# Hybrid attention and state-space layer: matrix steps, squares and weight copies in another order

### What is the reference?

```python
h = rms_norm(x, norm1_g)
proj = h @ w_in                                   # q | k | v | u | gates
attn_out, k_state, v_state = attend(q, k, v, sinks)    # window of 128, rope, sinks
ssm_out, hr, hi = s5_branch(u, h0_re, h0_im, ...)      # 32 groups of 16 channels, 64 complex states each
merged = (jax.nn.sigmoid(gates[..., :D_MODEL]) * (attn_out @ w_branch_attn)
          + jax.nn.sigmoid(gates[..., D_MODEL:]) * (ssm_out @ w_branch_ssm))
x = x + merged @ w_out
h2 = rms_norm(x, norm2_g)
x = x + (jax.nn.silu(h2 @ w_ffn_gate) * (h2 @ w_ffn_up)) @ w_ffn_down
# inside s5_branch: bu = bb @ u, an associative scan over positions,
# y = Re(C h) + D u, z = gelu(y), out = z * sigmoid(z @ w_glu + b_glu)
```

### What was edited?

The matrix steps K 0 to 2 move to x steps 26, 29 and 32, the B steps two x steps earlier. The squares of a tile are taken three steps ahead instead of two, with a fifth buffer for their sums. VectorE copies one tile less (16 to 22), and forms the block-diagonal factors later. GpSimd waits for `TT` before it issues the x and qkv loads, then issues copies 8 to 15 without pacing and 16 to 19 with it. In the second block, copies 20 to 27 stand ahead of the attention, 28 to 33 between its blocks, 34 to 39 behind it, and the last ten one slot earlier.

```diff
-        ON_DVE = range(15, 23)
+        ON_DVE = range(16, 23)
...
-            if x in (11, 15, 19, 23):
-                order.append(("B", (11, 15, 19, 23).index(x)))
+            if x in (9, 13, 17, 21):
+                order.append(("B", (9, 13, 17, 21).index(x)))
...
-            if x in (29, 32):
-                order.append(("K", (29, 32).index(x)))
+            if x in (26, 29, 32):
+                order.append(("K", (26, 29, 32).index(x)))
...
-        order += [("V", 1, 0), ("K", 2), ("V", 1, 1), ("K", 3), ("V", 1, 2), ("V", 1, 3)]
+        order += [("V", 1, 0), ("K", 3), ("V", 1, 1), ("V", 1, 2), ("V", 1, 3)]
...
-            squares(0); squares(1)
+            squares(0); squares(1); squares(2)
...
-                    if x + 2 <= SMP:
-                        squares(x + 2)
+                    if x + 3 <= SMP:
+                        squares(x + 3)
...
             e.wait_ge(S["kd_out"], 16)
+            e.wait_ge(S["tt_in"], 128)
             for j in range(4):
                 e.dma_start(out=xs_f[j], in_=xo[j * 128:j * 128 + 128, :].rearrange("(c s) d -> s c d", s=16)).then_inc(S["xa_in%d" % j], 16)
             e.dma_start(out=wqk, in_=w_qkv).then_inc(S["wqk_in"], 16)
-            e.wait_ge(S["tt_in"], 128)
-            for n in range(8, 22, 2):
-                paced_casts(e, n)
+            for n in range(8, 16):
+                cast(e, n)
+            paced_casts(e, 16); paced_casts(e, 18)
...
-        LATE_CASTS = [(36, 38), (40, 42), (44, 46), (48,)]
+        LATE_CASTS = [(40, 42), (44, 46), (48,), ()]
...
-            paced_casts(e, 22)
+            paced_casts(e, 20); paced_casts(e, 22)
+            paced_casts(e, 24); paced_casts(e, 26)
             e.wait_ge(S["kwin_f"], mk["kwin_smp"])
...
             for j in range(4):
                 row_norm(j, 0)
                 row_norm(j, 1)
-                paced_casts(e, 24 + 2 * j)
+                if j == 0:
+                    e.wait_ge(S["smp_kv"], 32)
+                    e.dma_start(out=KSb[127:128, :, :], in_=kws_o[:, 127:128, :].rearrange("b j e -> j b e")).then_inc(S["smp_ld"], 16)
+                    e.dma_start(out=VSb[127:128, :, :], in_=vws_o[:, 127:128, :].rearrange("b j e -> j b e")).then_inc(S["smp_ld"], 16)
+                else:
+                    paced_casts(e, 26 + 2 * j)
...
-            paced_casts(e, 32); paced_casts(e, 34)
+            paced_casts(e, 34); paced_casts(e, 36); paced_casts(e, 38)
```

More of the change, by code:

```diff
@@ L243, in build @@
         at_junk = apos["o"]
-        junk = carve([128, D], BF16); ssv = [carve([128, 1]) for _ in range(4)]
+        junk = carve([128, D], BF16); ssv = [carve([128, 1]) for _ in range(5)]
         lamr = carve([128, 16]); lami = carve([128, 16]); ldt = carve([128, 16])
@@ L484, in root_inverse @@
                 rows = rows_of(x)
-                ss = ssv[x % 4]
+                ss = ssv[x % 5]
                 e.wait_ge(S["rms"], x + 1)
@@ L728, in ssm_dve @@
             phasor_start()
-            b_diag()
             root_inverse(6)
             e.wait_ge(S["phasor0"], 2)
-            for n in (1, 2, 4):
+            root_inverse(7)
+            for n in (1, 2):
                 phasor_half(n, 0); phasor_half(n, 1)
-            root_inverse(7)
-            phasor_half(8, 0); phasor_half(8, 1)
             root_inverse(8)
+            for n in (4, 8):
+                phasor_half(n, 0); phasor_half(n, 1)
+            root_inverse(9)
             phasor_half(16, 0); phasor_half(16, 1)
-            root_inverse(9)
+            root_inverse(10)
             phasor_half(32, 0)
-            root_inverse(10)
+            root_inverse(11)
             phasor_half(32, 1)
-            root_inverse(11)
+            root_inverse(12)
             phasor_half(64, 0)
-            root_inverse(12)
+            root_inverse(13)
             phasor_half(64, 1)
-            root_inverse(13)
+            root_inverse(14); root_inverse(15)
             with_norm(wkv, wkv_f, 256, "wkv_s", "wkv_in", 16)
-            root_inverse(14)
+            b_diag()
+            root_inverse(16)
             for x in ON_DVE:
-                root_inverse(x)
                 xT_copy(x)
+                root_inverse(x + 1)
                 if x == 19:
@@ L754, in ssm_dve @@
                     rope(e, kvf[:, 0:128].rearrange("p (h d) -> p h d", d=64), 128, 16, 2, "kv0_rope", rtmp)
-            root_inverse(23); root_inverse(24)
+            root_inverse(24)
             scan_unit(0, 0, 25, 26)
@@ L782, in squares @@
                     e.wait_ge(S["sq"], x)
-                if x - 4 == KV0:
+                if x - 5 == KV0:
                     e.wait_ge(S["kv0"], 1)
-                elif x >= 4:
-                    e.wait_ge(S["u"], u_no(x - 4) + 1)
+                elif x >= 5:
+                    e.wait_ge(S["u"], u_no(x - 5) + 1)
                 e.activation(out=junk[0:rows, :], in_=xst[x % 5][0:rows, :], func=AF.Square, accum_out=ss[0:rows, :]).then_inc(S["sq"], 1)
@@ L803, in u_out @@
                 e.wait_ge(S["rinv"], x + 1)
-                ss = ssv[x % 4][0:rows, 0:1]
+                ss = ssv[x % 5][0:rows, 0:1]
                 if x == SMP:
@@ L842, in kv0 @@
                 e.wait_ge(S["rinv"], KV0 + 1)
-                e.activation(out=kvf, in_=ps[:, 0:256], func=AF.Copy, scale=ssv[KV0 % 4][:, 0:1]).then_inc(S["kv0"], 1)
+                e.activation(out=kvf, in_=ps[:, 0:256], func=AF.Copy, scale=ssv[KV0 % 5][:, 0:1]).then_inc(S["kv0"], 1)
                 freed["kv0"] = ("kv0", 1)
@@ L1442, in main_pool @@
             e.dma_start(out=vws_o[:, 127, :], in_=kvf2[0][0:NS, 128:256]).then_inc(S["smp_kv"], 16)
-            e.wait_ge(S["smp_kv"], 32)
-            e.dma_start(out=KSb[127:128, :, :], in_=kws_o[:, 127:128, :].rearrange("b j e -> j b e")).then_inc(S["smp_ld"], 16)
-            e.dma_start(out=VSb[127:128, :, :], in_=vws_o[:, 127:128, :].rearrange("b j e -> j b e")).then_inc(S["smp_ld"], 16)
             for j in range(4):
```

### Where does the old version spend its time?

One profiled execution on the slowest core, in us unless ns is written; L12 is line 12 of the kernel. 1 busy time (PEld: TensorE's weight loads), 2 busy tenths in 40 slices (PEclk: granted clock), 3 DMA queues, 4 the chain that ended last, 5 costly groups with the idle time before them and its releaser, 6 DMA issues.

```text
span 1308.6 us, 21338 instructions; the slowest of 8 cores (1280.4 to 1308.6 us)
## 1 busy us (share of the span) xinstructions
PE 1018.8 (78%) x6397; PEld 566.3 (43%) x6486; DVE 666.2 (51%) x1319; ACT 523.3 (40%) x1098; POOL 231.6 (18%) x201
## 2 busy tenths in 40 slices
PE   3687762065254599998899999999999989789993
PEld 2355431053131345443344544444544448468841
DVE  4841589815233245464355555455465545334443
ACT  4688740045344345453044654133644223332102
POOL 0548384010113200121010021100012101000000
PEclk9899975578585699999899999999999999989997
DMA  8444446998755984599779233568234348134412
GB/s 242 121 120 123 83 49 85 171 116 109 184 81 97 190 207 151 111 163 159 211 217 266 98 129 109 197 188 253 79 130 130 121 168 247 63 128 131 150 61 67
DMA packets 56590, 186.67 MB, mean 143 GB/s; under 512 B 12160, under 2 KB 18464, under 8 KB 55296
## 3 DMA queue, kind: packets, MB, share of 16 engines
q1 hardware_dynamic: 42944, 128.86, 32.5%
q0 software_dynamic: 13536, 56.43, 25.0%
HBM read 204.85 MB, written 37.03 MB: 185 GB/s over the span
## 4 chain that ended last, share of the span: by engine, by line
PE 48%; DVE 7%; issue 6%; ACT 5%; DMA 4%; POOL 2%; DVEq 0%; ACTq 0%; POOLq 0%; SPq 0%
PE ps L2072 13%; PE ps L2092 12%; PE ps L2037 11%; PE ps L2050 4%; DMA arena<-wcast 4%; PE vv L1971 4%; POOL arena L1427 2%; DVE arena L1559 2%; ACT arena L1833 2%; PE vv L1990 1%; DVE arena L1570 1%; ACT arena L1916 1%; PE ps L1961 1%; PE vv L2006 1%; DVE arena L1515 1%
## 5 line engine op out<-in xcount | busy, mean ns | idle before, releaser
L2072 PE MATMUL ps<-arena 128*128 128x512 bf16 (+1 forms) x1730 | 312.9, 339 | 2.3 <-ACT arena L1877 0.7
L2072 PEld LDWEIGHTS ps<-arena 128*128 128x128 bf16 x1760 | 171.1, 99 | 131.7 <-issue 4.6
L2092 PE MATMUL ps<-arena 128*128 128x512 bf16 (+1 forms) x734 | 164.7, 383 | 9.9 <-DMA arena<-wcast 9.1
L2037 PE MATMUL ps<-arena 128*128 128x512 bf16 (+1 forms) x792 | 147.3, 341 | 9.6 <-ACT arena L1852 7.0
L1902 ACT ACTIVATE arena<-ps 128x512 f32<-128x512 f32 (+1 forms) x110 | 56.6, 515 | 169.0 <-PE ps L2072 159.3
L1698 DVE SCALAR_TENSOR_TENSOR arena<-ps,arena 128x512 f32<-128x512 f32 (+1 forms) x102 | 70.5, 691 | 102.4 <-PE ps L2092 99.3
L2092 PEld LDWEIGHTS ps<-arena 128*128 128x128 bf16 (+1 forms) x748 | 72.6, 98 | 101.5 <-issue 17.5
L2037 PEld LDWEIGHTS ps<-arena 128*128 128x128 bf16 x800 | 78.4, 98 | 73.0 <-issue 13.6
L1670 DVE SCALAR_TENSOR_TENSOR arena<-arena,ps 128x512 f32<-128x512 f32 (+1 forms) x110 | 64.3, 584 | 87.7 <-ACT arena L1902 85.0
L1427 POOL TENSOR_TENSOR arena<-arena 128x1024 bf16<-128x1024 f32 x32 | 60.4, 1893 | 263.9 <-DVE arena L1572 263.9
L1674 DVE TENSOR_TENSOR arena<-ps,arena 128x512 bf16<-128x512 f32 (+1 forms) x110 | 64.7, 588 | 62.0 <-PE ps L2072 54.2
(11 more groups left out here) (243 smaller groups left out, 1472.1 us busy)
## 6 DMA issues: line engine op xcount, KB each, us to landing
arena<-wcast SPq DMA_DIRECT2D x192, 512.0 KB, 4.7
wcast<-wst POOLq DMA_DIRECT2D x48, 512.0 KB, 12.7
arena<-xo POOLq DMA_DIRECT2D x32, 512.0 KB, 12.5
y<-arena POOLq DMA_DIRECT2D x16, 512.0 KB, 5.1
arena<-xp SPq DMA_DIRECT2D x14, 512.0 KB, 5.5
arena<-xo SPq DMA_DIRECT2D x13, 512.0 KB, 4.8
arena<-w_u SPq DMA_DIRECT2D x1, 2048.0 KB, 13.3
arena<-kd SPq DMA_DIRECT2D x8, 256.0 KB, 20.8
```

The costliest lines, as they stand in the source:

```text
L2037: ins = e.matmul(ps[:, 0:n], lhsT=w[:, kc, dc], rhs=x[:, kc, c0:c0 + n], start=(kc == 0), stop=(kc == nk - 1))
L2072: ins = e.matmul(ps[:, 0:n], lhsT=w[:, kc, ff * 128:(ff + 1) * 128], rhs=h2T[:, kc, lc:lc + n], start=(kc == 0), stop=(kc == 7))
L2092: ins = e.matmul(ps[0:rows, :], lhsT=hT[:, fgp * 8 + kc, j * 128:j * 128 + rows], rhs=wd[kc // 4][:, kc % 4, :], start=(kc == 0), stop=(kc ...
```

### How long did it take before?

| what | value |
|---|---|
| time before, median of 3 runs | 1304.45 us (1304.4 to 1305.93) |
| profiled execution, its own time | 1310.11 us |
| span of its slowest core | 1308.6 us |
| TensorE busy | 1018.8 us (78%) |
| VectorE busy | 666.2 us (51%) |
| ScalarE busy | 523.3 us (40%) |
| GpSimd busy | 231.6 us (18%) |
| TensorE busy from 200 to 260 us | 6.34 us |
| TensorE busy from 320 to 340 us | 0 us |

### Faster or slower?

The kernel now needs 0.53% less time.

The changed kernel is 0.53% faster: the ratio to the kernel before is 0.9947, 95% interval 0.9927 to 0.9968. The median of its 13 runs is 1301.03 us, that of 13 runs of the kernel before beside them 1307.18. A gain of some 24 us was forecast, and about 7 came.

A forecast was written before the change was run, and what follows sets the result against it. It took the first block to be bound by GpSimd's copies behind the matrix's landing. Opening -20, attention +3 and down projection -7 gave about -24 us: 1280 us, range 1264 to 1297.

The forecast's parts named there:

- a second block that opens earlier: End of the first block: opening at 317 to 327 us instead of 342, 15 to 25 us saved, -20 in the sum.
- 3 lost in the attention: Second block's attention: denser copies in front of it may lose 2 to 5 us, +3 in the sum.
- 7 won because later copies go out earlier: Down projection: its 9.1 us wait should largely vanish as later copies go out earlier, -7 in the sum.
- its strongest way to end slower: Eight queued copies hold GpSimd's attention normalisation and late x loads stall ScalarE: about 30 us lost, 1311 us; slower 0.06.
- the early matrix steps: First block: matrix steps three x steps (some 15 us) earlier, GpSimd's parts ending about 16 us earlier, matrix landing at 235 to 245.
- the copy stream binds the opening: End of first block: after the matrix lands, loads (about 25 us) and two copy groups of 21 us precede the last four copies.
- TensorE's wait for the matrix: State-space stage, first output product: TensorE stands still 39.8 us for the shifted kernel matrix; most of that goes.
- the last four copies: End of the first block: GpSimd may issue them at 240 + 25 + 42 = 307 us.
- The closing gap: From the first block's last copies to the second block's opening: 10 us as before, or up to 20 for four copies.

### Why was the prediction wrong?

It forecast the right side and a size more than three times too large: 1280 us and about -24, where the ratio of 0.9947 is about -7 on 1304 us. Its sum was 20 us from a second block that opens earlier, 3 lost in the attention, and 7 won because later copies go out earlier.

**The main cause.** The change opened the second block only 11.2 us earlier (median of the cores, 334.5 to 323.3), where about 20 were forecast, and the new places of the copies inside that block gave much of it back: 5.8 us in the attention and 8.6 at the first gates, against 5.5 won in the feed-forward part and 2.0 behind it. With the second block's copies put back in their old order, and all else changed, the kernel took 0.9912 of the time of before (0.9886 to 0.9937), and attention (106.8 us) and gates (46.9) lasted about as before (106.0 and 46.6). The changed kernel is at 0.9947 (0.9927 to 0.9968). By these ratios the new order in the second block cost about 4.6 of some 11.5 us; the intervals overlap, so it is the stages that show this loss. The larger part of what was missing from the 24 us was thus missing in that kernel too: its opening is not 20 us earlier, and no 7 us come from the later copies.

**The first failed step: no term for the gates.** The forecast let later copies go out earlier and counted only what that wins at the down projection (7 us). It missed that these copies move while the ring loads the weights of the first gates. The chain of waits of the changed kernel (start, us, what) shows the load:

```profile
441.98 18.88 PE ps L2043 x80
460.93 22.74 DMA arena<-wcast
...
484.17 12.21 PE ps L2043 x44
```

Copies 36 to 39 were issued at 458.50, and a load of 512 KB that went out at 460.93 took 22.74 us, against 4.9 us for the median of all such loads; TensorE waited 9.5 us at the gates, where the kernel before had 1.9. With copies 36 to 49 alone put back, the gates shrank from 55.2 to 45.2 us, and 7.5 us were lost behind them, 5.5 of these ahead of the down projection: ratio 0.9949 (0.9927 to 0.9971), which the runs can't tell from 0.9947. The early copies did not remove a wait; they moved it from the down projection to the gates, and the 7 us that were counted for them came to nothing that the runs can show. The Trainium skill, page "DMA: Bandwidth & Descriptors", section "Queues, rings and completion order", says that each DMA engine goes round its queues packet by packet; the trace fits this, as the ring load on SyncE's queue slowed from 4.9 to 22.74 us beside the four copies on GpSimd's, but the order of the packets it doesn't show.

**The attention was sized at 2 to 5 us and lost 5.8.** The forecast named the mechanism, copies queued ahead of GpSimd's normalisation, and priced it a little low. GpSimd stood 39.51 us for copies 20 to 23, and the small write of the sample's keys and values behind copies 24 to 27 took until 392.8, when the next normalisations could start: 65.3 us after the opening (393.86 less 328.59), where before had 55.5 (397.29 less 341.81):

```profile
397.29 1.89 POOL L1427 TENSOR_TENSOR arena<-arena 128x1024 bf16<-128x1024 f32 x1 [4.45 <-DVE arena L1572]
```

With the old order put back, that stretch lasted as before, 55.5 us (379.35 less 323.82). Copies 20 to 23 ahead of the attention don't cost it by themselves: they stand there in that kernel too, and its attention took 106.8 us. Which of the others makes the loss (24 to 27 ahead of the attention, 28 to 33 between its blocks, or the loads of the sample's keys and values that moved with them) was not tested apart. The forecast had named this hold, together with late x loads that stall ScalarE, as its strongest way to end slower, at about 30 us; it came in kind, at these 5.8 us, and ScalarE's waits on x loads grew from 8.4 to 11.6 us.

**The second failed step: the early matrix steps were sized at 16 us and brought about 5.** They were to end GpSimd's parts 16 us earlier and, with the x and qkv loads no longer beside the matrix on the DMA, bring the matrix back at 235 to 245 us. The last matrix product started at 205.5 instead of 210.6 us (median of the cores), and on the slowest cores GpSimd saw the matrix land at 246.47 instead of 267.11, of which 16.0 us came by moving the x and qkv loads behind it alone (251.07). GpSimd's earlier parts moved forward by some 14 us, and fell on VectorE's phasor products and its scaling of the key and value weights. Of the kernel before, GpSimd's and VectorE's timelines:

```profile
81.41 13.53 POOL L1141 TENSOR_TENSOR arena<-arena 128x1024 f32<-128x1024 f32 x6 [25.69 <-PE ps L978]
...
69.37 3.88 DVE L463 TENSOR_TENSOR arena<-arena 128x1024 f32<-128x1024 f32 x3
...
77.24 2.17 DVE L492 TENSOR_SCALAR arena<-arena,g1p 128x256 bf16<-128x256 f32 x8
```

and of the changed kernel:

```profile
67.08 16.46 POOL L1143 TENSOR_TENSOR arena<-arena 128x1024 f32<-128x1024 f32 x6 [11.47 <-PE ps L980]
...
72.56 9.11 DVE L463 TENSOR_TENSOR arena<-arena 128x1024 f32<-128x1024 f32 x3
...
89.31 7.66 DVE L492 TENSOR_SCALAR arena<-arena,g1p 128x256 bf16<-128x256 f32 x8
...
186.43 3.22 DVE L638 TENSOR_TENSOR_SCAN arena<-arena 128x128 f32<-128x128 f32 x1
...
213.55 0.46 DVE L638 TENSOR_TENSOR_SCAN arena<-arena 128x128 f32<-128x128 f32 x1
```

ScalarE then stood 7.37 us for the key and value projection. Its timeline in the changed kernel (projection, last root, last u):

```profile
102.03 0.47 ACT L845 ACTIVATE arena<-ps,arena 128x256 f32<-128x256 f32 x1 [7.37 <-PE ps L961]
...
190.49 0.69 ACT L814 ACTIVATE arena<-ps,arena 128x512 bf16<-128x512 f32 x1 [10.08 <-DVE arena L487]
...
195.31 0.68 ACT L809 ACTIVATE arena<-ps,arena 16x512 bf16<-16x512 f32 x1 [1.98 <-PE ps L961]
```

and in the kernel before (last root, last u):

```profile
178.66 0.69 ACT L812 ACTIVATE arena<-ps,arena 128x512 bf16<-128x512 f32 x1 [10.75 <-DVE arena L487]
...
183.45 0.68 ACT L807 ACTIVATE arena<-ps,arena 16x512 bf16<-16x512 f32 x1 [1.94 <-PE ps L959]
```

On these two cores the changed kernel's u was 7.3 us ahead at the eighth x step (51.84 for 59.11), 4.7 us behind at the projection (102.03 for 97.36) and 11.9 us behind at the last (195.31 for 183.45). The long wait for a root (VectorE's part of a tile's root mean square) is no part of that, as the kernel before has it too (10.75 us, now 10.08); what made the lag grow behind the projection, beyond the 3.33 us on an x load, stays open. So the steps were earlier by count and the x stage later by clock. With the matrix steps, the squares and VectorE's order put back, and the copies as changed, VectorE's three products and its scaling took 3.88 and 2.17 us again, the opening came 3.6 us later and the kernel took 0.9996 of the time of before (0.9975 to 1.0018): the little that the early steps brought is what was left of the gain. The Trainium skill, page "GPSIMD Engine Reference", section "8. Key points", says that GpSimd shares its memory interfaces with VectorE, with contention for instructions with two inputs there or in a two-port mode; the trace agrees for those with two such inputs, at 3.22 against 0.46 us for a scan and 9.11 against 3.88 us for three products. The scaling, 7.66 against 2.17 us, has one tensor input, and no run here shows in which mode it ran.

**Right: the copy stream binds the opening.** That it closes the first block, and not TensorE's wait for the matrix, is shown by moving the one wait in the kernel before, so that the matrix's load goes first: TensorE had the matrix 16 us earlier, and the second block opened at 338.7 instead of 334.5. With copies 20 and 21 then moved over the boundary it opened at 327.7, and the kernel took 0.9960 (0.9946 to 0.9974). So what the change won at the opening is mainly these two copies, 11 us; the early matrix steps added 3.6, and the matrix's load first cost 4.2 by itself.

The forecast's times along this chain were in part luck. It had the last four copies go out at 307 us, and on the slowest core they went out at 306.86; but GpSimd saw the matrix at 246.47 and not at 240, 6.5 us late, and from there to those copies it took 60.4 us and not 67. The closing gap was set at 10 to 20 us and came at 19.79, the upper end, with four copies open. So the second block, forecast at 317 to 327, opened at 328.59: 13.2 us earlier on the slowest cores, 11.2 on the median, for the 20 in the sum. Of the 39.8 us for which TensorE waited for the matrix, most was to go, and 20.7 stayed, off the path; of the 19.1 us that TensorE saved there, 12 went into its wait across the opening, which grew from 37.9 to 49.9 us.

### What carries over to other kernels?

When an engine that issues transfers also works in the attention's path, count three things for each transfer that is moved: what its queue position holds back, what it meets on the DMA at its new time, and which boundary waits for it to land. A long wait of TensorE (39.8 us here) is worth nothing if the stage ends on something else: look for the chain that closes the stage, here the copies that had yet to land. Take a change of many parts apart: the changed kernel with only its second block's copies put back took 0.9912 of the time of before, the whole change 0.9947, though the intervals overlap. A step moved forward by its number can arrive hardly earlier by the clock if the work it brings forward slows the engine beside it.

### What did the runs show of the hardware?

The boundary between the blocks waits for copies that GpSimd has issued and that no instruction waits for: in two profiles read closely (kernel before and changed kernel) the engines started some 4 us after the last bytes, and the gap behind the last issue was 9.3 to 9.9 us with two copies open (kernel before, and the same with the matrix's load first) and 17.6 to 19.8 us with four (changed kernel, and the kernel with the matrix's load first and two copies fewer). Two copies fewer moved the opening by 11 us, about 5.5 us for each, though nothing in the first block reads them.

VectorE's instructions with their operands in the on-chip memory were two to seven times as long while GpSimd worked on tensors there (three products 3.88 to 9.11 us, eight weight scalings 2.17 to 7.66, a scan 0.46 to 3.22), but its products that read an operand from TensorE's accumulators kept their 0.69 us beside GpSimd (at 184.44 us in the kernel before, while GpSimd worked from 183.71 to 186.20).
